# Forgetting attention computed by pairs of heads: forget sums added into the logits, rows normed by the transposition, outputs made by channel

## The chip, the cores and the metric

One core of one Trainium2 chip. The metric is device microseconds of the whole program, of which three runs of the kernel before are shown. Times in the text are microseconds unless ns is said. PE is TensorE, DVE VectorE, ACT ScalarE, POOL GpSimd, SP SyncE.

## What is computed

Two transformer blocks run one after the other on 256 tokens of width 1024. The change touches the second one's mixer, which has two halves: a gated delta rule of 4 heads (dimension 128), and a forgetting attention of 8 heads (dimension 64):

```
def forgetting_attention(q, k, v, log_f):
    scale = d ** -0.5
    c = jnp.cumsum(log_f, axis=1)
    ...
        logits = einsum('bhqd,bhkd->bhqk', q[:, :, q0:q1], k[:, :, :q1]) * scale
        logits = logits + c[:, :, q0:q1, None] - c[:, :, None, :q1]
        logits = where(causal, logits, -inf)
        prob = softmax(logits, axis=-1)
        outs.append(einsum('bhqk,bhkd->bhqd', prob, v[:, :, :q1]))
...
h = h + concatenate([o_g, o_f], axis=-1) @ w_out
```

## The kernel before

Each engine has its own program, written out by hand; the engines wait for each other by counting semaphores, and each runs its instructions strictly in the order of its program. The large products take their weights through a ring of three groups (1 MB each): SP loads one, ACT rounds it (`w_hi`, a CAST of 128x2048), DVE subtracts (`w_lo`), and PE makes three products of the parts. Those products are of type fp32r; the small products of the mixer are fp32, and each shows in the trace as two MATMUL records.

In the stretch of the change PE's program is: six tiles of the delta rule's channels (`gdn_tiles`), between them the sums of its decay and, in four blocks, the **forget sums** (`forget_sums`, lines 2278 to 2280: products with a triangle of ones, which ACT copies to `neg_c`, line 926); transposes of the normed rows `qk_n` (line 1914); two tiles of the attention's q and k (`fox_tiles`); then the inverse of a triangular matrix of 128x128 per head and half of the tokens, by six levels. DVE prepares its first level (lines 1625 and 1626: products of `cT`, a mask `level` and `ident`), `qkT` and `vb`. POOL makes each level's masked copy `cTl` (line 599, `level_of`), and `k_beta` and `k_dec` (line 589).

A level is on PE: 8 products with `cTl` (line 2433), 8 transposes of the inverse, a step of the attention, 8 products (line 2452, or 2450 in the last) for which ACT must have copied the level's first product (`og`) and the transposed inverse (`r`), and then a large product that fills the time until DVE has updated the inverse (line 1688): the tiles `fox_v` (two), `fox` (two more), `z` (two). A **step of the attention** (`FOX_STEPS`) makes the logits of head i (lines 2376 and 2377), transposes the weights of head i - 1 (three transposes, line 1914) and multiplies head i - 2 by v (lines 2394 to 2396). Between these DVE scales the logits and adds `neg_c` (line 1644), POOL masks the two diagonal blocks (line 472), DVE takes the maxima and negates them (lines 1650 and 1651), ACT takes the exponentials with their sums (line 1017) and copies the transposed weights out (line 1024), and DVE divides the output by the sum (lines 1656 and 1659) into `mix`. Behind the levels the four feature tiles of the attention in `mix` are transposed (`mix_pair(0)`, `mix_pair(1)`) and split into high and low parts for the output product `att_out`.

The names `r`, `ps` and `og` are buffers: `ps` is PSUM (8 banks of 512 columns), `r` stands for several.

Of the kernel before, what the change touches and what calls it, by code (L numbers as in the profile page):

```python
# [43 lines left out]
FH, FD = 8, 64  # L44
PLE = 256
LEVELS = (2, 4, 8, 16, 32, 64)

FOX_STEPS = ((1, None), (2, None), (3, 4), (5, 6), (7, 8), (9, None))
# [3 lines left out]
MIX_PAIRS = (2, 3, 0, 1)  # L52
# [82 lines left out]
def two_blocks(nc, I, out):  # L135
# [5 lines left out]
    with ExitStack() as ctx:  # L141
# [20 lines left out]
        for kind, n in (("tr", KD // 2), ("hi", KD), ("hT", KD)):  # L162
            FAMILY[kind] = (("norm1", KD), ("y1", n), ("norm2", n), ("norm3", n), ("mix", KD // 2), ("norm4", n),
                            ("norm5", n))
# [124 lines left out]
        with ExitStack() as b2:  # L289
# [21 lines left out]
            neg_c = sb(b2, "neg_c", [P, FH, T])  # L311
# [17 lines left out]
            fsum = sb(b2, "fsum", [P, 2, 4])  # L329
            og = sb(b2, "og", [P, TT, NB])  # L330
# [128 lines left out]
        def _(pool):  # L459
# [107 lines left out]
            link(pool.memset(level[:], 1.0))  # L567
            for i in range(6):
# [42 lines left out]
            fox_mask(0)  # L611
# [19 lines left out]
        def _(act):  # L631
# [304 lines left out]
            def fox_evac(m):  # L936
                s, j = at["fox"][m], FOX_ORDER[m]
                hi_until(s + 3)
                act.wait_ge(group_used, s + 1)
                act.copy(foxT[:, 2 * j:2 * j + 2, :], ps[:, m if m < 2 else 3, :].rearrange("p (f t) -> p f t", f=2))\  # L940
                    .then_inc(S("fox_T"), 2)
                hi_until(s + 4)
# [18 lines left out]
            fsum_out(0)  # L961
# [6 lines left out]
            fsum_out(1)  # L968
            gdn_mid(4, ahead=False)
            fsum_out(2)  # L970
# [3 lines left out]
            fsum_out(3)  # L974
# [37 lines left out]
            def fox_exp(h):  # L1012
                act.wait_ge(S("fox_max"), h + 1)
                act.wait_ge(S("logit_masked"), 2 * h + 2)
                for t, part in ((0, slice(0, P)), (1, slice(P, 3 * P))):
                    row = logit[:, h % 2, part]
                    act.activation(row, row, ACT.Exp, bias=fsum[:, h % 2, t:t + 1],
                                   accum_out=fsum[:, h % 2, 2 + t:3 + t]).then_inc(S("prob2_ready"), 1)

            def prT_out(h):  # L1020
                act.wait_ge(S("prT_mm"), h + 1)
                if h >= 2:
                    act.wait_ge(S("fox_mm"), h - 1)
                act.copy(prT[:, h % 2, :], ps[:, 1, 0:3 * P]).then_inc(S("prT_ready"), 1)

            def fox_step(i):
                if 1 <= i <= FH:
                    prT_out(i - 1)
                if i < FH:
                    fox_exp(i)  # L1030

            between = (lambda: v_out(1), lambda: fox_evac(2), lambda: fox_evac(3), lambda: z_out(0), lambda: z_out(1), None)
            fox_step(0)
            v_out(0)
            for i in range(len(LEVELS)):
# [8 lines left out]
                fox_step(FOX_STEPS[i][0])  # L1044
                if between[i] is not None:
                    between[i]()
# [1540 lines left out]
```

## Time and profile before

| | us |
|---|---|
| median of 3 runs | 847.24 (845.95 to 849.98) |
| the profiled execution, its own time | 847.14 |
| its span | 845.4 |
| its mean granted clock of PE | 0.983 |

A row of the timeline gives the start from the beginning of the span, the duration, the engine, the line of the kernel, the operation, what it writes and reads, the shapes, how many instructions are merged, and in brackets the idle time of the engine just before and what ended it. PE's records overlap, since a product begins before the last one has drained: the time that one costs is the distance from its start to the next one's start, not its duration.

### The profile page before, as it was taken

The page shows a single profiled execution, that of the slowest core. Times are in us where ns is not written, and L with a number is a line of the kernel's source. Part 1 is how long each engine was busy: PE and PEld are TensorE (multiplying, and loading weights), DVE is VectorE, ACT ScalarE, POOL GpSimd, SP SyncE. Part 2 cuts the span into 40 slices and gives each one's busy share as a digit, 9 for nine tenths or more (in the row PEclk, how much of TensorE's full clock was granted, in tenths as well). Part 3 has the DMA queues.
Part 4 walks back from the last instruction along what each step waited for, and adds up shares of the span by engine and source line. Part 5 has one row for each costly group of instructions (what it writes and reads, how often), then busy time and mean ns, then how long its engine had stood idle before and what let it go on. Part 6 is the DMA issues. An engine that isn't in the chain of part 4 may idle for free. (4 is left out here: it accounts for less than half of the span.)

```text
span 845.4 us, 12696 instructions
## 1 busy us (share of the span) xinstructions
PE 802.2 (95%) x5135; PEld 712.6 (84%) x5135; DVE 512.2 (61%) x686; ACT 385.7 (46%) x523; POOL 99.3 (12%) x166
## 2 busy tenths in 40 slices
PE   4799999999899999999989999999999999999996
PEld 3578777877799999987789988988799999988885
DVE  0474789866675667685477885454464554554354
ACT  2433413444565555524367544546354344333273
POOL 3010221401100000000070314110000000000000
PEclk9998999999899999999989999999999999999998
DMA  9946577722166645586633342311455556545531
GB/s 329 375 129 211 163 257 261 268 82 99 51 200 199 198 160 188 187 282 230 198 90 114 105 145 101 101 51 52 148 188 187 164 196 197 161 165 199 173 100 50
DMA packets 102445, 142.74 MB, mean 169 GB/s; under 512 B 6263, under 2 KB 62080, under 8 KB 102400
## 3 DMA queue, kind: packets, MB, share of 16 engines
q1 hardware_dynamic: 96688, 138.42, 48.7%
q10 hardware_dynamic: 5648, 3.69, 1.6%
q8 instruction: 31, 0.51, 0.2%
q14 instruction: 14, 0.11, 0.0%
q0 software_dynamic: 64, 0.01, 0.0%
HBM read 141.05 MB, written 1.05 MB: 168 GB/s over the span
## 5 line engine op out<-in xcount | busy, mean ns | idle before, releaser
L1791 PE MATMUL ps<-h_hi,w_hi 128*128 128x256 f32 x720 | 204.6, 284 | 0.9 <-DVE w_lo L1176 0.9
L1792 PE MATMUL ps<-h_lo,w_hi 128*128 128x256 f32 x720 | 203.8, 283 | 0.0
L1793 PE MATMUL ps<-h_hi,w_lo 128*128 128x256 f32 x720 | 203.8, 283 | 0.0
L1176 DVE TENSOR_TENSOR w_lo<-raw,w_hi 128x2048 fp32r<-128x2048 f32 (+1 forms) x62 | 137.5, 2225 | 72.8 <-ACT w_hi L641 72.5
L641 ACT CAST w_hi<-raw 128x2048 fp32r<-128x2048 f32 (+1 forms) x62 | 114.8, 1853 | 92.5 <-PE ps L1793 57.4
L1791 PEld LDWEIGHTS ps<-h_hi,w_hi 128*128 128x128 f32 x720 | 138.2, 192 | 1.1 <-DVE w_lo L1176 1.1
L1792 PEld LDWEIGHTS ps<-h_lo,w_hi 128*128 128x128 f32 x720 | 138.2, 192 | 0.0
L1793 PEld LDWEIGHTS ps<-h_hi,w_lo 128*128 128x128 f32 x720 | 138.2, 192 | 0.0
L1184 DVE TENSOR_TENSOR w_lo<-raw,w_hi 128x2048 fp32r<-128x2048 f32 x44 | 100.7, 2289 | 60.6 <-ACT w_hi L649 60.6
L649 ACT CAST w_hi<-raw 128x2048 fp32r<-128x2048 f32 x44 | 83.6, 1899 | 51.2 <-PE ps L1793 51.2
L1791 PE MATMUL ps<-w_hi,h_hi 128*128 128x512 f32 x200 | 81.3, 407 | 2.9 <-DVE r L1401 1.7
L1793 PE MATMUL ps<-w_hi,h_lo 128*128 128x512 f32 x200 | 79.1, 395 | 0.0
L1792 PE MATMUL ps<-w_lo,h_hi 128*128 128x512 f32 x200 | 79.0, 395 | 0.0
L1791 PE MATMUL ps<-w_hi,act_hi 128*128 128x512 f32 x176 | 70.1, 398 | 0.0
L1792 PE MATMUL ps<-w_lo,act_hi 128*128 128x512 f32 x176 | 69.6, 395 | 0.0
L1793 PE MATMUL ps<-w_hi,act_lo 128*128 128x512 f32 x176 | 69.6, 395 | 0.0
L1791 PEld LDWEIGHTS ps<-w_hi,h_hi 128*128 128x128 f32 x200 | 38.1, 191 | 13.0 <-DVE w_lo L1176 2.1
L1793 PEld LDWEIGHTS ps<-w_hi,h_lo 128*128 128x128 f32 x200 | 38.1, 191 | 8.3
L1792 PEld LDWEIGHTS ps<-w_lo,h_hi 128*128 128x128 f32 x200 | 38.2, 191 | 7.3
L1791 PEld LDWEIGHTS ps<-w_hi,act_hi 128*128 128x128 f32 x176 | 33.1, 188 | 8.2 <-issue 0.2
L1792 PEld LDWEIGHTS ps<-w_lo,act_hi 128*128 128x128 f32 x176 | 33.1, 188 | 8.1 <-issue 0.2
L466 POOL TENSOR_SCALAR ss<-ss 128x1 f32<-128x1 f32 x14 | 4.4, 314 | 301.5 <-ACT junk L659 301.3
(383 smaller groups left out, 1283.8 us busy)
## 6 DMA issues: line engine op xcount, KB each, us to landing
raw<-in_ffn_up_w SPq DMA_DIRECT2D x22, 1024.0 KB, 5.1
raw<-in_w_gate_up SPq DMA_DIRECT2D x22, 1024.0 KB, 5.1
raw<-in_ada_w SPq DMA_DIRECT2D x16, 1024.0 KB, 5.3
raw<-in_w_in SPq DMA_DIRECT2D x14, 1024.0 KB, 5.2
raw<-in_m_in_w SPq DMA_DIRECT2D x11, 1024.0 KB, 5.2
raw<-in_ffn_down_w SPq DMA_DIRECT2D x10, 1024.0 KB, 5.1
raw<-in_w_down SPq DMA_DIRECT2D x10, 1024.0 KB, 5.0
raw<-in_m_out_w SPq DMA_DIRECT2D x4, 1024.0 KB, 5.3
```

What stands on the lines that cost most here:

```text
L466: link(pool.tensor_scalar(s, s, ss[:, c0 + TT:c0 + TT + 1], EPS, ALU.add, ALU.add))
L641: act.copy(part_view(w_hi, s), raw_view(split[s])).then_inc(hi_ready, 1)
L649: act.copy(part_view(w_hi, s), raw_view(split[s])).then_inc(hi_ready, 1)
L1176: dve.tensor_tensor(part_view(w_lo, s), raw_view(split[s]), part_view(w_hi, s).bitcast(F32), ALU.subtract).then_inc(lo_ready, 1)
L1184: dve.tensor_tensor(part_view(w_lo, s), raw_view(split[s]), part_view(w_hi, s).bitcast(F32), ALU.subtract).then_inc(lo_ready, 1)
L1791: pe.matmul(dst, l_hi, r_hi, start=first, stop=False)
L1792: pe.matmul(dst, l_hi, r_lo, start=False, stop=False)
L1793: return pe.matmul(dst, l_lo, r_hi, start=False, stop=last)
```

## The change

Two heads are now computed together, and each of the four pairs has these parts:

- **Logits** (`fox_logits`): the forget sums are no longer made beforehand. Into the banks of the pair, PE makes six products of the negated logarithms with triangles of ones (per head one of 256 columns and two of 128), and adds the four products of q and k to them; the two heads lie in the two halves of the partitions, and their products alternate. The scale is put on q when ACT copies it out.
- **Row maxima** (`fox_max`): DVE adds a mask `later` to the diagonal blocks in PSUM, takes the maxima of both heads and negates them. POOL has no mask to make. ACT takes the exponentials from PSUM (`fox_exp`), four per pair.
- **Transposition** (`fox_transpose`): DVE multiplies `ident` by the reciprocal row sums (`fox_diag`, in the buffer `q_exp`, of the pair four blocks of 128), and PE multiplies each block of weights by it: transposed and normed at once, as six fp32 products of 128 columns where there were transposes.
- **Outputs** (`fox_out`): v is the stationary side, so that the output comes by channel (64 partitions per head, 256 tokens); the transposes of the attention's part of `mix` are gone, and ACT and DVE split the result into `fox_hi` and `fox_lo`.

The steps of the pairs are put at other places in the levels. The diff, cut:

```diff
-            neg_c = sb(b2, "neg_c", [P, FH, T])
+            fox_hi = sb(b2, "fox_hi", [P, FP, T], F32R)
+            fox_lo = sb(b2, "fox_lo", [P, FP, T], F32R)
...
+            row_max, row_sum = (fsum[:, i].rearrange("p (t h) -> p t h", t=TT) for i in range(2))
+            row_diag = q_exp[:].rearrange("p (a n) -> p a n", n=P)
+            later = sb(b2, "later", [P, P])
...
+            link(pool.memset(later[:], 0.0))
+            link(keep(later[:], ALU.is_ge, [[-1, P]], 1, fill=NEG))
...
-            def fox_mask(h):
-
-                pool.wait_ge(S("logit_ready"), TT * (h + 1))
-                for c in (0, 2 * P):
-                    keep(logit[:, h % 2, c:c + P], ALU.is_ge, [[-1, P]], 1, fill=NEG).then_inc(S("logit_masked"), 1)
-
             pool.wait_ge(S("cT_full"), TT)
             pool.wait_ge(S("level_ready"), 1)
             level_of(0)
-            fox_mask(0)
             level_of(1)
             by_head(k_beta[:], qk_n[:, 1, 1, :], egc[:, 1, :], "k_beta_ready")
             by_head(k_dec[:], qk_n[:, 1, 0, :], egc[:, 2, :], "k_dec_ready")
-            for i in range(1, FH):
-                fox_mask(i)
-                if i + 1 < len(LEVELS):
-                    level_of(i + 1)
+            for i in range(2, len(LEVELS)):
+                level_of(i)
...
-            def fsum_out(i):
-                act.wait_ge(S("fsum_mm"), i + 1)
-                act.activation(neg_c[:, 2 * i:2 * i + 2, :], ps[:, 7, :].rearrange("p (b t) -> p b t", b=2), ACT.Copy,
-                               scale=-1.0).then_inc(S("neg_c_out"), 1)
...
+            def fox_exp(i):
+                act.wait_ge(S("fox_max"), i + 1)
+                for h in range(2):
+                    for t, part in ((0, slice(0, P)), (1, slice(P, 3 * P))):
+                        act.activation(logit[:, h, part], ps[:, h, part], ACT.Exp, bias=row_max[:, t, h:h + 1],
+                                       accum_out=row_sum[:, t, h:h + 1]).then_inc(S("prob2_ready"), 1)
+
+            def prT_out(i):
+                act.wait_ge(S("prT_mm"), i + 1)
+                act.copy(prT[:], ps[:, 0:2, 0:3 * P]).then_inc(S("prT_ready"), 1)
+
+            def fox_hi_out(i):
+                act.wait_ge(S("fox_mm"), i + 1)
+                act.copy(fox_hi[:, i, :], ps[:, 2, 0:T]).then_inc(S("fox_hi_ready"), 1)
+
+            fox_exp(0)
             v_out(0)
...
+                if i == 0:
+                    prT_out(0)
+                    v_out(1)
+                    fox_exp(1)
+                elif i == 1:
+                    fox_hi_out(0)
+                    prT_out(1)
+                    fox_evac(2)
+                elif i == 2:
+                    fox_hi_out(1)
+                    fox_evac(3)
+                elif i == 3:
+                    fox_exp(2)
+                    z_out(0)
+                elif i == 4:
+                    prT_out(2)
+                    z_out(1)
+                    fox_exp(3)
+                else:
+                    fox_hi_out(2)
+                    prT_out(3)
...
+            def fox_max(i):
+                dve.wait_ge(S("logit_mm"), i + 1)
+                blocks = ps[:, 0:2, 0:3 * P].rearrange("p h (a n) -> p h a n", n=P)[:, :, ::2, :]
+                link(dve.tensor_tensor(blocks, blocks, later[:].unsqueeze(1).unsqueeze(1).to_broadcast([P, 2, 2, P]), ALU.add))
                 for t, part in ((0, slice(0, P)), (1, slice(P, 3 * P))):
-                    dve.scalar_tensor_tensor(logit[:, h % 2, part], ps[:, 0, part], FD ** -0.5,
-                                             neg_c[:, h, 0:(t + 1) * P], ALU.mult, ALU.add).then_inc(S("logit_ready"), 1)
-
-            def fox_max(h):
-                dve.wait_ge(S("logit_masked"), 2 * h + 2)
-                for t, part in ((0, slice(0, P)), (1, slice(P, 3 * P))):
-                    link(dve.tensor_reduce(fsum[:, h % 2, t:t + 1], logit[:, h % 2, part], AX_X, ALU.max))
-                dve.tensor_scalar(fsum[:, h % 2, 0:2], fsum[:, h % 2, 0:2], -1.0, None, ALU.mult).then_inc(S("fox_max"), 1)
-
-            def fox_done(h):
-
-                dve.wait_ge(S("fox_mm"), h + 1)
-                link(dve.reciprocal(fsum[:, h % 2, 2:4], fsum[:, h % 2, 2:4]))
-                for t in range(TT):
-                    c = GH * GD + FD * h
-                    dve.tensor_scalar(mix[:, t, c:c + FD], ps[:, 2, t * FD:(t + 1) * FD], fsum[:, h % 2, 2 + t:3 + t], None,
-                                      ALU.mult).then_inc(S("fox_done"), 1)
-
-            def fox_step(i, update=None):
-
-                if i < FH:
-                    fox_logits(i)
-                if i >= 2:
-                    fox_done(i - 2)
-                if update is not None:
-                    update()
-                if i < FH:
-                    fox_max(i)
-
-            fox_step(0)
+                    link(dve.tensor_reduce(row_max[:, t, :], ps[:, 0:2, part], AX_X, ALU.max))
+                dve.tensor_scalar(fsum[:, 0, :], fsum[:, 0, :], -1.0, None, ALU.mult).then_inc(S("fox_max"), 1)
+
+            def fox_diag(i):
+                dve.wait_ge(S("prob2_ready"), 4 * (i + 1))
+                link(dve.reciprocal(fsum[:, 1, :], fsum[:, 1, :]))
+                if i == 0:
+                    dve.wait_ge(S("q_expT_mm"), 1)
+                dve.tensor_tensor(row_diag, ident[:].unsqueeze(1).to_broadcast([P, 4, P]),
+                                  fsum[:, 1, :].unsqueeze(2).to_broadcast([P, 4, P]), ALU.mult).then_inc(S("row_diag"), 1)
+
+            def fox_lo_out(i):
+                dve.wait_ge(S("fox_hi_ready"), i + 1)
+                lo_part(fox_lo[:, i, :], ps[:, 2, 0:T], fox_hi[:, i, :], "fox_done")
...
+            fox_max(0)
+            fox_diag(0)
+            update(0)
+            lo_until(at["fox_v"][0] + 4)
+            fox_max(1)
+            dve.wait_ge(S("q_exp_ready"), 1)
+            dve.wait_ge(S("k_beta_ready"), 1)
+            dve.wait_ge(S("k_dec_ready"), 1)
+            dve.wait_ge(S("gT_mm"), GH)
+            fox_diag(1)
+            fox_lo_out(0)
+            update(1)
+            lo_until(at["fox"][2] + 3)
+            fox_lo_out(1)
+            update(2)
+            lo_until(at["fox"][3] + 3)
+            fox_max(2)
+            update(3)
+            lo_until(at["z"][0] + 3)
+            fox_diag(2)
+            update(4)
+            lo_until(A0 + 2)
+            fox_max(3)
+            fox_lo_out(2)
+            fox_diag(3)
+            update(5)
...
-            def forget_sums(i):
-
-                if i == 0:
-                    pe.wait_ge(S("sgate_ready"), 2)
-                else:
-                    pe.wait_ge(S("neg_c_out"), i)
-                for b in range(2):
-                    f0, f1 = (lf2[:, t, 2 * i + b:2 * i + b + 1].to_broadcast([P, P]) for t in range(TT))
-                    c = b * T
-                    pe.matmul(ps[:, 7, c:c + P], f0, s_le_t[:], start=True, stop=True)
-                    pe.matmul(ps[:, 7, c + P:c + T], f0, ones[:], start=True, stop=False)
-                    ins = pe.matmul(ps[:, 7, c + P:c + T], f1, s_le_t[:], start=False, stop=True)
-                ins.then_inc(S("fsum_mm"), 1)
...
+            def fox_logits(i):
+                if i == 0:
+                    pe.wait_ge(S("sgate_ready"), 2)
+                    pe.wait_ge(S("prT_ready"), i)
+                if i == FP // 2:
+                for h in range(2):
+                    f0, f1 = (lf2[:, t, 2 * i + h:2 * i + h + 1].to_broadcast([P, P]) for t in range(TT))
+                    pe.matmul(ps[:, h, 0:2 * P], f0, s_le_t[:].unsqueeze(1).to_broadcast([P, 2, P]), start=True, stop=False)
+                    pe.matmul(ps[:, h, 2 * P:3 * P], f0, ones[:], start=False, stop=False)
+                    pe.matmul(ps[:, h, 2 * P:3 * P], f1, s_le_t[:], start=False, stop=False)
+                for t, part, keys in ((0, slice(0, P), slice(0, P)), (1, slice(P, 3 * P), slice(0, T))):
+                    for h in range(2):
+                        row = slice(FD * h, FD * h + FD)
+                        ins = pe.matmul(ps[:, h, part], foxT[row, i, t * P:(t + 1) * P], foxT[row, FP + i, keys],
+                                        start=False, stop=t == 1)
+                ins.then_inc(S("logit_mm"), 1)
+            def fox_transpose(i):
+                pe.wait_ge(S("row_diag"), i + 1)
+                for h in range(2):
+                    for a in range(3):
+                        ins = pe.matmul(ps[:, h, a * P:(a + 1) * P], logit[:, h, a * P:(a + 1) * P],
+                                        row_diag[:, 2 * min(a, 1) + h, :], start=True, stop=True)
+            def fox_out(i):
+                pe.wait_ge(S("prT_ready"), i + 1)
+                if i == 0:
+                    pe.wait_ge(S("fox_done"), i)
+                for s in range(TT):
+                    for h in range(2):
+                        c = slice((2 * i + h) * FD, (2 * i + h + 1) * FD)
+                        ins = pe.matmul(ps[FD * h:FD * h + FD, 2, s * P:T], fox_v[:, s, c], prT[:, h, 2 * P * s:2 * P + s * P],
+                                        start=s == 0, stop=s == 1)
+                ins.then_inc(S("fox_mm"), 1)
+            fox_logits(0)
...
+                if i in (1, 2, 5):
+                    fox_out((0, 1, None, None, 2)[i - 1])
+                if i in (0, 1, 4):
+                    fox_transpose((0, 1, None, None, 2)[i])
+                if i == 3:
+                    fox_logits(2)
...
+                if i in (0, 4):
+                    fox_logits(1 if i == 0 else 3)
+
+            fox_transpose(3)
...
-            mix_pair(0)
-            mix_pair(1)
+            fox_out(3)
```

POOL's program, from the first level's copy on. Before:

```order
L599 TENSOR_TENSOR cTl<-cT,level 128x1024 [waits level_ready,cT_full]
L472 AFFINE_SELECT r<-r 128x128 [waits logit_ready]
L472 AFFINE_SELECT r<-r 128x128
L599 TENSOR_TENSOR cTl<-cT,level 128x1024
L589 TENSOR_TENSOR k_beta<-qk_n,egc 128x512
L589 TENSOR_TENSOR k_dec<-qk_n,egc 128x512
L472 AFFINE_SELECT r<-r 128x128 [waits logit_ready]
```

And in the changed kernel:

```order
L605 TENSOR_TENSOR cTl<-cT,level 128x1024 [waits level_ready,cT_full]
L605 TENSOR_TENSOR cTl<-cT,level 128x1024
L595 TENSOR_TENSOR k_beta<-qk_n,egc 128x512
L595 TENSOR_TENSOR k_dec<-qk_n,egc 128x512
L605 TENSOR_TENSOR cTl<-cT,level 128x1024 [waits xs_mm] x4
```

The second level's copy, `k_beta` and `k_dec` stood behind a wait for the first head's logits; now nothing stands between them and the first level's copy.

PE's program in level 1, between the first product and the second. Before:

```order
L1914 MATMUL ps<-ident,r 128x128 x8
L2376 MATMUL ps<-foxT 128x128 [waits logit_ready]
L2377 MATMUL ps<-foxT 128x256
L1914 MATMUL ps<-ident,r 128x128 [waits prT_ready,prob2_ready]
L1914 MATMUL ps<-ident,r 128x128 x2
L2394 MATMUL ps<-fox_v,r 128x64 [waits fox_v_out,prT_ready]
L2395 MATMUL ps<-fox_v,r 128x64
L2396 MATMUL ps<-fox_v,r 128x64
L2452 MATMUL ps<-og,r 128x128 [waits turned,xs_ready]
```

And in the changed kernel, where the logits of the second pair stand ahead of the level (lines 2343 to 2349 are the last products of level 0):

```order
L2349 MATMUL ps<-foxT 128x256 x2
L2400 MATMUL ps<-r,cTl 128x128 [waits inv_ready,cTl_ready]
L2400 MATMUL ps<-r,cTl 128x128 x3
L2400 MATMUL ps<-r,cTl 128x128 [waits inv_ready]
L2400 MATMUL ps<-r,cTl 128x128 x3
L1898 MATMUL ps<-ident,r 128x128 x8
L2372 MATMUL ps<-r,fox_v 64x256 [waits fox_v_out,prT_ready]
L2372 MATMUL ps<-r,fox_v 64x256
L2372 MATMUL ps<-r,fox_v 64x128 x2
L2358 MATMUL ps<-q_exp,r 128x128 [waits row_diag]
L2358 MATMUL ps<-q_exp,r 128x128 x5
L2424 MATMUL ps<-og,r 128x128 [waits turned,xs_ready]
```

The weights that a step transposes belonged to the head one step (a level or half of one) back; now the pair's logits, maxima, exponentials and reciprocals all lie between the logits at the end of level 0 and the six products of line 2358 in level 1, and PE waits for the last of them (`row_diag`).

## Rows read from the trace of the kernel before

**Rows 1.** The page's part 1: busy us (share of the span), instructions.
```profile
PE 802.2 (95%) x5135; PEld 712.6 (84%) x5135; DVE 512.2 (61%) x686; ACT 385.7 (46%) x523; POOL 99.3 (12%) x166
```

**Rows 2.** Timeline, PE, first block of forget sums (columns as explained above).
```profile
454.93 0.39 PE L2278 MATMUL ps<-s_le_t,lf 128*128 128x128 f32 x2
...
456.19 0.36 PE L1791 MATMUL ps<-h_hi,w_hi 128*128 128x256 f32 x1
```

**Rows 3.** Timeline, end of the normed rows: DVE's last product, PE's transposes of it.
```profile
478.41 0.69 DVE L1579 TENSOR_TENSOR qk_n<-ps,rstd 128x512 f32<-128x512 f32 x1 [0.68 <-POOL rstd L583]
...
479.57 0.38 PE L1914 MATMUL ps<-ident,qk_n 128*128 128x128 f32 x2
```

**Rows 4.** Timeline, PE's idle times over 0.25 us from 499.8 to 581.
```profile
501.77 0.66 PE L1914 MATMUL ps<-ident,r 128*128 128x128 f32 x4 [0.43 <-DVE r L1626]
...
503.06 0.63 PE L1914 MATMUL ps<-ident,q_exp 128*128 128x128 f32 x4 [0.63 <-DVE qkT L1630]
...
504.16 0.50 PE L1791 MATMUL ps<-w_hi,h_hi 128*128 128x512 f32 x1 [0.47 <-DVE vb L1634]
...
545.50 0.46 PE L2376 MATMUL ps<-foxT 64*128 64x128 f32 x2 [0.82 <-ACT foxT L940]
...
580.68 0.57 PE L2463 MATMUL ps<-vb,r 128*128 128x128 f32 x3 [0.87 <-DVE r L1690]
```

**Rows 5.** Timeline, DVE and then POOL, 496 to 511 us.
```profile
496.74 2.92 DVE L1625 TENSOR_TENSOR r<-cT,level 128x512 f32<-128x512 f32 x1
499.70 0.69 DVE L1626 TENSOR_TENSOR r<-ident,r 128x512 f32<-128x512 f32 x1
500.31 0.69 DVE L1625 TENSOR_TENSOR r<-cT,level 128x512 f32<-128x512 f32 x1
...
508.34 1.58 DVE L1651 TENSOR_SCALAR fsum<-fsum 128x2 f32<-128x2 f32 x1
...
496.72 2.40 POOL L599 TENSOR_TENSOR cTl<-cT,level 128x1024 f32<-128x1024 f32 x1 [16.49 <-DVE cT L1619]
...
507.50 2.39 POOL L599 TENSOR_TENSOR cTl<-cT,level 128x1024 f32<-128x1024 f32 x1
509.85 1.04 POOL L589 TENSOR_TENSOR k_beta<-qk_n,egc 128x512 f32<-128x512 f32 x1
```

**Rows 6.** Timeline, PE, level 1 up to the second product.
```profile
520.12 1.95 PE L2433 MATMUL ps<-r,cTl 128*128 128x128 f32 x16
...
521.90 1.04 PE L1914 MATMUL ps<-ident,r 128*128 128x128 f32 x8
...
522.87 0.48 PE L2376 MATMUL ps<-foxT 64*128 64x128 f32 x2
...
523.72 0.55 PE L1914 MATMUL ps<-ident,r 128*128 128x128 f32 x3
...
524.11 0.33 PE L2394 MATMUL ps<-fox_v,r 128*128 128x64 f32 x2
...
524.72 0.33 PE L2452 MATMUL ps<-og,r 128*128 128x128 f32 x1
```

**Rows 7.** Timeline, level 1: ACT's copies, exponentials and cast; DVE's maxima.
```profile
522.59 1.08 ACT L946 COPY r<-ps 128x512 f32<-128x512 f32 x2
...
528.34 0.40 ACT L1017 ACTIVATE r<-r,fsum 128x128 f32<-128x128 f32 x1 [3.56 <-DVE fsum L1651]
...
529.24 1.89 ACT L641 CAST w_hi<-raw 128x2048 fp32r<-128x2048 f32 x1
...
527.37 0.73 DVE L1650 TENSOR_REDUCE fsum<-r 128x1 f32<-128x128 f32 x2
```

**Rows 8.** Timeline, PE: four products of 512 columns into 32 partitions each.
```profile
20.45 1.06 PE L1935 MATMUL ps<-acc,cpad 128*32 128x512 f32 x8
```

**Rows 9.** A long gap of PE; the windows behind it (PEclk third from last).
```profile
427.99 0.79 PE L1904 MATMUL ps<-diag,x 128*128 128x128 f32 x2 [3.09 <-DVE diag L1206]
...
428.00:434.00 6.00, 6.00 (x28) 6.00 (x29) 3.44 (x8) 4.70 (x9) 5.16 (x13) 0.50 0.12 7
```

More of the change, by code:

```diff
@@ L939, in fox_evac @@
                 act.wait_ge(group_used, s + 1)
-                act.copy(foxT[:, 2 * j:2 * j + 2, :], ps[:, m if m < 2 else 3, :].rearrange("p (f t) -> p f t", f=2))\
-                    .then_inc(S("fox_T"), 2)
+                act.activation(foxT[:, 2 * j:2 * j + 2, :], ps[:, m if m < 2 else 3, :].rearrange("p (f t) -> p f t", f=2),
+                               ACT.Copy, scale=FD ** -0.5 if j < 2 else 1.0).then_inc(S("fox_T"), 2)
                 hi_until(s + 4)
@@ L1043, in _ @@
                     bank_out(invT[:, GH * t:GH * (t + 1), :].rearrange("p h t -> p (h t)"), 6 + t, "turned")
-                fox_step(FOX_STEPS[i][0])
-                if between[i] is not None:
-                    between[i]()
-                if FOX_STEPS[i][1] is not None:
-                    fox_step(FOX_STEPS[i][1])
+                if i == 0:
[19 more added lines that the diff above has]
+                    prT_out(3)
             act.wait_ge(S("u_mm"), 1)
@@ L1673, in _ @@
-            fox_step(0)
-            A0 = at["att_out"][0]
-            lo_next = (at["fox_v"][0] + 4, at["fox"][2] + 3, at["fox"][3] + 3, at["z"][0] + 3, A0 + 2, A0 + 2)
-            for i in range(len(LEVELS)):
-                if i == 1:
-                    dve.wait_ge(S("q_exp_ready"), 1)
-                    dve.wait_ge(S("k_beta_ready"), 1)
-                    dve.wait_ge(S("k_dec_ready"), 1)
-                    dve.wait_ge(S("gT_mm"), GH)
-                def update():
-                    for t in range(TT):
-                        dve.wait_ge(S("y_mm"), TT * i + t + 1)
-                        if i < len(LEVELS) - 1:
-                            ins = dve.tensor_tensor(all_heads(inv, t), all_heads(inv, t), bank(6 + t), ALU.subtract)
-                        else:
-                            ins = dve.tensor_tensor(all_heads(invT, t), all_heads(invT, t), bank(4 + t), ALU.subtract)
-                        ins.then_inc(S("inv_ready"), 1)
-                fox_step(FOX_STEPS[i][0], update)
-                if FOX_STEPS[i][1] is not None and i == 4:
-                    fox_step(FOX_STEPS[i][1])
-                lo_until(lo_next[i])
-                if FOX_STEPS[i][1] is not None and i != 4:
-                    fox_step(FOX_STEPS[i][1])
@@ new lines, in fox_lo_out, with update @@
+            def fox_lo_out(i):
+                dve.wait_ge(S("fox_hi_ready"), i + 1)
+                lo_part(fox_lo[:, i, :], ps[:, 2, 0:T], fox_hi[:, i, :], "fox_done")
+            def update(i):
+                for t in range(TT):
+                    dve.wait_ge(S("y_mm"), TT * i + t + 1)
+                    if i < len(LEVELS) - 1:
+                        ins = dve.tensor_tensor(all_heads(inv, t), all_heads(inv, t), bank(6 + t), ALU.subtract)
+                    else:
+                        ins = dve.tensor_tensor(all_heads(invT, t), all_heads(invT, t), bank(4 + t), ALU.subtract)
+                    ins.then_inc(S("inv_ready"), 1)
@@ L1705, in mix_lo @@
[L1705 to L1712 removed]
+                pair, src = slice(2 * i, 2 * i + 2), ps[:, 4 + i, :].rearrange("p (f t) -> p f t", f=2)
+                dve.scalar_tensor_tensor(h_lo[:, pair, :], src, pcol("gdn_norm", 0), h_hi[:, pair, :].bitcast(F32),
+                                         ALU.mult, ALU.subtract).then_inc(S("hT"), 1)
@@ L1713, in _ @@
+            fox_lo_out(3)
             dve.wait_ge(S("u_out"), TT)
@@ L2488, in att_out @@
                 half, n = i // 2, i % 2
-                k0 = 2 * MIX_PAIRS[2 * half]
+                a_hi, a_lo = (h_hi, h_lo) if half else (fox_hi, fox_lo)
                 hi, lo = weights(at["att_out"][0] + i)
                 tok = slice(t * P, (t + 1) * P)
+                if i == 0 and t == 0:
+                    pe.wait_ge(S("fox_done"), FP)
+                    pe.wait_ge(S("z_out"), TT)
                 for kk in range(GH):
-                    if n == 0 and t == 0 and kk % 2 == 0:
-                        pe.wait_ge(S("hT"), base("hT", "mix") + 2 * half + kk // 2 + 1)
-                    ins = mm3(ps[:, OUT_BANKS[n][t], :], (h_hi[:, k0 + kk, tok], h_lo[:, k0 + kk, tok]),
+                    if n == 0 and t == 0 and half and kk % 2 == 0:
+                        pe.wait_ge(S("hT"), base("hT", "mix") + kk // 2 + 1)
+                    ins = mm3(ps[:, OUT_BANKS[n][t], :], (a_hi[:, kk, tok], a_lo[:, kk, tok]),
                               (hi[:, kk, :], lo[:, kk, :]), half == 0 and kk == 0, half == 1 and kk == GH - 1)
```

115 lines of the change are left out of this document (16 added, 99 removed).

## The prediction

> **What bounds the kernel now.** First the page's part 1 [rows 1]: PE is busy for 802.2 of 845.4 us, DVE for 512.2, ACT for 385.7, POOL for 99.3. So work taken from ACT, DVE or POOL is worth nothing in itself; what counts is PE's own work and PE's waits. Then PE's timeline around the change. From 454.93 to 600 its records follow each other without a gap but for the waits of [rows 4]: 0.43, 0.63 and 0.47 around 502 to 504, where DVE prepares the inverse's first level, then 0.82 at 545.50 for ACT's `foxT` and 0.87 at 580.68 for DVE's last update. The reader is to see that PE hardly waits in the six levels, and that the two places where it does are where other engines' chains end. Last the timelines of DVE, POOL and ACT there [rows 3, 5, 7]: they give the lengths of the chains that the change moves closer to PE. The profiled execution took 847.14, the median of the runs 847.24; the sum below is made against 847.14. I count a difference of over 0.5% (4.2 us) as one that a measurement can tell.
>
> **1. The forget sums leave the channel tiles: -0.5.** One block runs from 454.93 to 456.19 [rows 2]: 1.26 for six fp32 products of 128 columns, 0.21 each; four blocks are 5.0 us of PE, and PE needs them no more there. But behind the last tile PE transposes `qk_n`, and it starts that at 479.57, while DVE's product ends at 478.41 + 0.69 = 479.10 [rows 3]. DVE's chain there is held by POOL's `rstd` (0.68 of waiting), not by PE. So PE can come only 0.47 earlier, and the other 4.5 turn into a wait for `qk_n`. Ends: 0 and -5.0 (if the chain began earlier too); I take -0.5, since the row shows a wait for POOL ahead of it.
>
> **2. The first pair's logits: 0.** The pair needs forget sums of eight times 128 columns, 8 x 0.21 = 1.7, and four products of q and k. One head's two cost 0.85 (522.87 to 523.72) [rows 6]. The two heads lie in different rows of the array. No row shows such products; the nearest are four products into different 32 columns of it, which took 1.06 in all for what would be 16 x 0.21 = 3.4 one after another [rows 8], so they ran beside each other. I take the same here: 0.85 for both heads, 2.55 for a pair; the other end is 1.7 and 3.4. For rows the Trainium skill says the same ("TensorE: Matmul & The Clock Gate", Part 3: Packing small matmuls): products in different row groups run at the same time; by it a pair costs 2.55, and no run here shows it yet. The first pair's additional 1.7 lies where PE waits 1.53 already [rows 4], and where term 3 adds to the wait: nothing on the path.
>
> **3. POOL and DVE meet ahead of the levels: +4.3.** The order rows show that POOL's second level copy, `k_beta` and `k_dec` now follow the first copy at once. POOL's copy takes 2.39 and `k_beta` 1.04; `k_dec` has the same shape: 4.47 in all [rows 5]. That falls on DVE's three products for the first level (lines 1626, 1625, 1626, now 1619, 1618, 1619). What do they do to each other? DVE's first product of line 1625 began at 496.74, 0.02 behind POOL's copy at 496.72, and took 2.92 where the next one took 0.69; it ended 0.54 behind POOL's end. At 508.34, under POOL's next copy (507.50 to 509.89), a product of two columns took 1.58 and ended at 509.92. So a DVE operation that starts behind POOL's waits for POOL's end and then runs. With three POOL operations in a row and three products of DVE, one of POOL's goes ahead of each, and the last product ends 4.47 later, less the 0.2 of POOL's own hand-overs: 4.3. `k_beta` and `k_dec` are the same operation as the copy, so I take the copy's row for them; the ends are 2.4 (only the copy does it) and 4.5, and 0 if none did. The Trainium skill has a rule for it ("SBUF — State Buffer", Who interferes with whom): the two engines share a port pair, and the one that comes second is blocked for the whole of the other's operation, if DVE's has two inputs in SBUF. By it all three block, which gives 4.3; the trace agrees with it in the 2.92. Behind those products stand `qkT` and `vb` on DVE, and PE's transposes and the first `fox_v` tile wait for all: the tile begins at 504.16 - 0.5 + 4.3 = 508.0.
>
> **4. The levels: PE's work +0.65.** Before: seven heads' logits at 0.85, eight times three transposes at 0.39, eight outputs at 0.61 [rows 6]: 13.95. After: three pairs' logits at 2.55, four times six transposing products (the forget block's row, 1.26 [rows 2]), three outputs. An output is two products of 256 and two of 128 columns in two halves of the columns; beside each other they take three times 0.21, 0.63, else 1.26; I take 0.63 [rows 8]. Together 7.65 + 5.04 + 1.89 = 14.6.
>
> **5. A wait in level 1: +3.9.** The order rows show the second pair's logits at the end of level 0 and their transposition in level 1, ahead of the level's second product. Between lie: DVE's mask (like a 128x512 product, 0.69), the maxima of both heads (0.73 for one [rows 7], here some 1.15), their scaling (some 0.2), ACT's four exponentials (528.34 to 529.24 is one head: 0.90, so 1.8), DVE's reciprocals and `fox_diag` (0.9), and some 0.4 of hand-overs: 5.1. PE's cover is the level's first product 1.78, eight transposes 0.97 [rows 6] and the output 0.63: 3.4. That leaves 1.7. But POOL's next level copy starts at the end of the first product, 1.78 behind the logits, and DVE's scaling at about 0.1 + 0.69 + 1.15 = 1.95: just behind it, as at 508.34. Then it waits for POOL's end, 1.78 + 2.39 = 4.17, which is 2.2 more: 3.9 in all. Ends: 0 (shorter maxima) and 3.9; I take 3.9. Behind the waiting PE stand the level's second product, and DVE's update. The two pairs that come later have a large tile between logits and transposition, so no wait.
>
> **6. A wait in level 5: +2.3.** ACT's exponentials of the last pair stand ahead of the copies of the transposed inverse, for which the level's second product waits. Mask, maxima and scaling 2.05, exponentials 1.8, two copies 1.08 [rows 7], hand-overs 0.8: 5.7 against a cover of 3.4. Ends: 0, if ACT comes to the exponentials early, and 3.
>
> **7. Level 2: +0.6.** ACT copies the weights of the second pair late, after the wait of term 5, and still has two `foxT` halves and a cast of 1.89 [rows 7] to do before it comes to the level's first copies. Ends: 0 and 1.9.
>
> **8. Waits that go: -1.7.** Those for `foxT` (0.82) and for the last update (0.87) [rows 4], since both chains now end while PE is occupied or late. Ends: 0 and -1.7.
>
> **9. Behind the levels: -0.35.** Eight transposes of `mix` (0.97 [rows 6]) give way to one output (0.63). POOL's masks, DVE's scaling of the logits and ACT's copies of forget sums go too, at nothing: PE did not wait for them [rows 4].
>
> Sum: -0.5 + 4.3 + 0.65 + 3.9 + 2.3 + 0.6 - 1.7 - 0.35 = **+9.2**.
>
> **10. The clock: +1.7.** At 427.99 PE had waited 3.09, and in the six microseconds from there the granted clock was 0.50, 1.2 GHz [rows 9]: half of six, 3.0, lost. The new waits ahead of the `fox_v` tile and in level 1 are as long. Ends: 0 and 6 (both). I count something over one half of one such drop. In all 847.14 + 9.2 + 1.7 = **858.0**.
>
> **Rivals.**
> - **Faster: PE bounds everywhere.** The work on PE falls by 5.0 + 0.35 and rises by 1.7 + 0.65: -3.0; if all five waits of [rows 4] vanish too (3.2), -6.2: 840.9. It decides if the first `fox_v` tile begins before 500. For it speaks PE's 95%; against it that DVE's chain has only 0.47 of margin [rows 3]. Chance 0.07.
> - **POOL doesn't hold DVE.** Without term 3, and with 1.7 in term 5: 9.2 - 4.3 - 2.2 = +2.7, no clock drop: 849.8. For it: what `k_beta` and `k_dec` do to DVE no row shows, and an operation could slip in between two of POOL's. Against: the 2.92 and the 1.58, both of which end within 0.6 of POOL's end. Chance 0.12.
> - **DVE's scaling comes first in level 1**, or isn't held at all: term 5 is 1.7, and 855.8; without a clock drop 854.1. A change of 0.15 in the maxima decides. By the Trainium skill (the same section) the scaling, with one input in SBUF, would be held only in a two-port mode of DVE's; the 1.58 shows that such a one is held here. Chance 0.20.
> - **The halves of rows run one after another**, and both waits cost clock: 0.85 more for each of three pairs, and 2.5 of clock: 863. Chance 0.15.
>
> **How the numbers follow.** The forecast's own case has 0.46, with 855 to 861. Slower by over 0.5% are this one, the third and the fourth: 0.81; within 0.5% the second, 0.12; faster the first, 0.07. The range leaves out the first and the outer ends of the second and fourth: 850.5 to 863.5.
>
> **What would show it.** Line 1619 and line 1618 of DVE at 2 to 3 us where they took 0.69, POOL's three operations beside them, and the first `fox_v` tile at 508 (term 3). A wait of PE for `row_diag` of 1.7 or 3.9 in level 1, with DVE's scaling (line 1638) short or as long as POOL's copy. A wait of PE for the transposed inverse in level 5. Logits of line 2349 that start in pairs, or not. A granted clock of 0.5 behind a gap. The prediction is wrong if PE's waits from 500 to 600 come to less than about 5 us.

## The result, and the profile after

The changed kernel takes 857.34 us (median of 4 runs, 854.77 to 859.16) where the kernel before takes 847.66 (4 runs): the ratio is 1.012, with an interval of 1.0095 to 1.0144. The forecast was 858.0 with 850.5 to 863.5. Slower, then, and by about the amount forecast. The profiled execution took 858.37, with a span of 856.6. Its busy time, against [rows 1]:

```profile
PE 806.0 (94%) x5135; PEld 715.4 (84%) x5135; DVE 509.9 (60%) x649; ACT 383.5 (45%) x517; POOL 97.0 (11%) x152
```

PE is busy for only 3.8 longer while the span grew by 11.2: most of it is waiting. Where it went shows best in stretches between marks of PE's program (starts of the first decay sum, of the transposes of `qk_n`, of the products with `gT`, of the first `fox_v` tile, of level 0, of the products with `vb` behind the levels, of the output product, of the next norm):

| from ... to | before | after | difference | terms of the forecast |
|---|---|---|---|---|
| decay sums ... `qk_n` | 27.09 | 26.23 | -0.86 | 1: -0.5 |
| `qk_n` ... `gT` products | 9.87 | 10.82 | +0.95 | none |
| ... first `fox_v` tile | 14.72 | 18.74 | +4.02 | 3: +4.3 |
| that tile | 5.58 | 7.56 | +1.98 | 10: +1.7 |
| the six levels | 70.94 | 76.07 | +5.13 | 4 to 8: +5.75 |
| ... output product | 6.27 | 6.32 | +0.05 | 9: -0.35 |
| ... next norm | 26.38 | 26.54 | +0.16 | |
| ... end of the span | 232.07 | 232.85 | +0.78 | none |

That is 12.2, less 1.0 by which this execution happened to be early at the first mark. The medians lie 9.7 apart, the two profiled executions 11.2.

Ahead of the levels, DVE and POOL (timeline; what answers to [rows 5]):

```profile
496.23 2.92 DVE L1618 TENSOR_TENSOR r<-cT,level 128x512 f32<-128x512 f32 x1
499.19 2.73 DVE L1619 TENSOR_TENSOR r<-ident,r 128x512 f32<-128x512 f32 x1
501.83 1.52 DVE L1618 TENSOR_TENSOR r<-cT,level 128x512 f32<-128x512 f32 x1
503.39 1.41 DVE L1619 TENSOR_TENSOR r<-ident,r 128x512 f32<-128x512 f32 x1
...
496.21 5.16 POOL L605 TENSOR_TENSOR cTl<-cT,level 128x1024 f32<-128x1024 f32 x2 [17.44 <-DVE cT L1612]
501.32 1.49 POOL L595 TENSOR_TENSOR k_beta<-qk_n,egc 128x512 f32<-128x512 f32 x1
502.78 1.48 POOL L595 TENSOR_TENSOR k_dec<-qk_n,egc 128x512 f32<-128x512 f32 x1
```

Three DVE products of 0.69 now take 2.73, 1.52 and 1.41, together 3.6 longer, with POOL's copies, `k_beta` and `k_dec` running beside them. POOL's operations are longer too: 1.49 and 1.48 where `k_beta` took 1.04. DVE's last three products end 0.54 or 0.55 behind the end of the POOL operation beside them, and `k_beta` and `k_dec` end some 0.9 behind the end of the DVE product beside them: the two engines take turns, and each waits for the other.

PE's waits (timeline; what answers to [rows 3, 4]), with the rows behind two of them:

```profile
477.70 3.43 PE L1898 MATMUL ps<-ident,qk_n 128*128 128x128 f32 x16 [3.71 <-DVE qk_n L1572]
...
504.86 1.12 PE L1898 MATMUL ps<-ident,r 128*128 128x128 f32 x4 [2.24 <-DVE r L1619]
...
507.26 0.80 PE L1775 MATMUL ps<-w_hi,h_hi 128*128 128x512 f32 x1
...
532.99 0.49 PE L2358 MATMUL ps<-q_exp,r 128*128 128x128 f32 x2 [1.37 <-DVE q_exp L1645]
...
546.22 2.02 PE L2424 MATMUL ps<-og,r 128*128 128x128 f32 x16 [0.63 <-ACT r L938]
...
586.06 3.29 PE L2422 MATMUL ps<-r,og 128*128 128x128 f32 x16 [1.83 <-ACT r L938]
```

The waits are those of terms 1, 3, 5, 7 and 6, in this order; 0.28 and 0.17 at 501.97 and 506.15 belong to the second one. Those of [rows 4] at `foxT` and at the last update are gone. The 16 transposes of `qk_n` last 3.43 where they lasted 1.91 before, without a wait ahead of them:

```profile
479.57 1.91 PE L1914 MATMUL ps<-ident,qk_n 128*128 128x128 f32 x16
```

The 16 products of level 5 last 3.29, where those of level 2 above last 2.02. That is the clock, in the windows (PEclk third from last):

```profile
477.70:480.90 3.20, 3.20 (x16) 3.20 (x17) 3.06 (x7) 0.79 (x3) 1.04 (x1) 0.52 0.00 0
507.30:514.80 7.50, 7.50 (x24) 6.02 (x25) 4.87 (x7) 3.56 (x10) 0.00 (x0) 0.72 0.42 142
586.10:589.10 3.00, 3.00 (x16) 3.00 (x17) 1.80 (x4) 0.58 (x2) 0.00 (x0) 0.58 0.03 5
```

Behind each of the three longest waits (3.71, the 2.7 ahead of the tile, 1.83) the mean granted clock is 0.52, 0.72 and 0.58: all or a part of the stretch ran at 1.2 GHz, where the tile of before had 1.00. Level 1, where the forecast weighed POOL's copy against DVE's scaling:

```profile
529.93 0.17 DVE L1638 TENSOR_SCALAR fsum<-fsum 128x4 f32<-128x4 f32 x1
...
530.03 2.36 POOL L605 TENSOR_TENSOR cTl<-cT,level 128x1024 f32<-128x1024 f32 x1 [10.81 <-PE ps L2400]
...
527.04 0.93 PE L2349 MATMUL ps<-foxT 64*128 64x128 f32 x8
527.89 2.05 PE L2400 MATMUL ps<-r,cTl 128*128 128x128 f32 x16
```

DVE's scaling (line 1638) began 0.10 ahead of POOL and took 0.17. The four products of q and k (eight records at line 2349) cost 527.89 - 527.04 = 0.85, what one head's two cost before [rows 6]: the two halves of the rows do run side by side.

### The profile page after: what moved, and what is told of

It is laid out like the page before. It is cut to its first block and busy times, and to the rows that moved or that the text cites. A ratio compares the mean times of both kernels' runs of the same rounds, so it can differ in the third digit from the quotient of the medians.

```text
span 856.6 us, 12593 instructions
## 1 busy us (share of the span) xinstructions
PE 806.0 (94%) x5135; PEld 715.4 (84%) x5135; DVE 509.9 (60%) x649; ACT 383.5 (45%) x517; POOL 97.0 (11%) x152
## 3 DMA queue, kind: packets, MB, share of 16 engines
q10 hardware_dynamic: 5648, 3.69, 1.6%
## 5 line engine op out<-in xcount | busy, mean ns | idle before, releaser
L1775 PE MATMUL ps<-w_hi,h_hi 128*128 128x512 f32 x184 | 75.4, 410 | 2.2 <-DVE r L1394 1.4
L1776 PE MATMUL ps<-w_lo,h_hi 128*128 128x512 f32 x184 | 73.1, 398 | 0.0
L1777 PE MATMUL ps<-w_hi,h_lo 128*128 128x512 f32 x184 | 73.1, 397 | 0.0
L1775 PEld LDWEIGHTS ps<-w_hi,h_hi 128*128 128x128 f32 x184 | 35.4, 192 | 12.1 <-DVE w_lo L1169 1.8
L1777 PEld LDWEIGHTS ps<-w_hi,h_lo 128*128 128x128 f32 x184 | 35.4, 192 | 7.8
L1776 PEld LDWEIGHTS ps<-w_lo,h_hi 128*128 128x128 f32 x184 | 35.5, 193 | 7.0
L1777 PEld LDWEIGHTS ps<-w_hi,act_lo 128*128 128x128 f32 x176 | 33.1, 188 | 8.0
```

The source lines that it names most:

```text
L1775: pe.matmul(dst, l_hi, r_hi, start=first, stop=False)
L1776: pe.matmul(dst, l_hi, r_lo, start=False, stop=False)
L1777: return pe.matmul(dst, l_lo, r_hi, start=False, stop=last)
```

## The experiments

The ratios are to the kernel before on the same chip and in the same rounds; a reference for all is the changed kernel's 1.012.

**POOL's order.** First the second level copy, `k_beta` and `k_dec` behind DVE's first level:

```diff
             level_of(0)
+            pool.wait_ge(S("inv_ready"), TT)
             level_of(1)
```

> The changed kernel, with POOL's second level copy, k_beta and k_dec behind a wait for the first level of the inverse. Theory (a POOL operation that reads SBUF holds up DVE's products of two SBUF operands): DVE's lines 1619, 1618, 1619 fall from 2.73, 1.52 and 1.41 to 0.69 each, the first fox_v tile begins 3.5 earlier and keeps the full clock (2.0 more): about 5.5 less than the changed kernel, 851.8, ratio to before 1.005. Rival (DVE or PE is late there for another reason): the three durations may fall, but the tile begins no earlier, 857.

Measured: 852.18, ratio 1.0062 (1.0037 to 1.0086). DVE, and POOL behind its wait (timeline):

```profile
495.47 2.91 DVE L1619 TENSOR_TENSOR r<-cT,level 128x512 f32<-128x512 f32 x1
498.41 0.69 DVE L1620 TENSOR_TENSOR r<-ident,r 128x512 f32<-128x512 f32 x1
499.02 0.69 DVE L1619 TENSOR_TENSOR r<-cT,level 128x512 f32<-128x512 f32 x1
499.74 0.69 DVE L1620 TENSOR_TENSOR r<-ident,r 128x512 f32<-128x512 f32 x1
502.74 2.28 DVE L1170 TENSOR_TENSOR w_lo<-raw,w_hi 128x2048 fp32r<-128x2048 f32 x1
...
502.83 3.10 POOL L595 TENSOR_TENSOR k_beta<-qk_n,egc 128x512 f32<-128x512 f32 x1
```

The other three products are back at 0.69, the stretch ahead of the tile falls from 18.74 to 15.13, the tile from 7.56 to 5.60. The theory holds, and nearly to the size. The last row shows the other direction: `k_beta`, begun 0.09 behind DVE's `w_lo` (two operands in SBUF, 2.28), takes 3.10 instead of 1.04, and ends 0.91 behind it. The first product, beside the first copy, still takes 2.91. So the wait was put ahead of `level_of(0)` too:

> As the last one, but the first level copy waits too, so DVE's first product (2.92 in both kernels) is free as well. Theory: all four products at 0.69, which takes DVE off the path, and PE's own logits set the start of the tile: some 0.7 less than with the last one, 851.1. Rival (what holds DVE's first product is not POOL, but its own operands): it stays at 2.92, and the time equals that of the last one.

Measured: 851.70, ratio 1.0050 (1.0028 to 1.0073), not to be told from the last one by its time, but by its trace:

```profile
499.11 0.69 DVE L1619 TENSOR_TENSOR r<-cT,level 128x512 f32<-128x512 f32 x1
499.83 0.69 DVE L1620 TENSOR_TENSOR r<-ident,r 128x512 f32<-128x512 f32 x1
...
508.36 0.46 DVE L1639 TENSOR_SCALAR fsum<-fsum 128x4 f32<-128x4 f32 x1
...
502.02 6.78 POOL L605 TENSOR_TENSOR cTl<-cT,level 128x1024 f32<-128x1024 f32 x2 [20.57 <-DVE r L1620]
```

The first product takes 0.69: it was POOL, in the kernel before as well. PE's wait ahead of the tile is gone, and the stretch is 14.38. DVE's scaling of four columns, begun under POOL's second copy, took 0.46 instead of 0.17 and ended at 508.82, 0.02 behind POOL's end (502.02 + 6.78): the mechanism of term 5 exists; in the changed kernel's level 1 the scaling was only just early enough.

The mirror: the kernel before, with POOL in the changed kernel's order and nothing else:

```diff
             level_of(0)
-            fox_mask(0)
             level_of(1)
...
+            fox_mask(0)
```

> The kernel before, with nothing changed but POOL's order: the second level copy, k_beta and k_dec ahead of the first head's mask, as the changed kernel has them. Theory: DVE's lines 1626, 1625, 1626 grow by 3.7 together, PE waits that much longer ahead of the first fox_v tile and loses some 2 us of clock behind it: 853.4, ratio 1.007. Rival (the other work of the changed kernel sets that wait): no difference from before, ratio 1.000.

Measured: 852.20, ratio 1.0063 (1.0042 to 1.0084). DVE and PE (timeline):

```profile
497.79 2.72 DVE L1626 TENSOR_TENSOR r<-ident,r 128x512 f32<-128x512 f32 x1
...
500.57 1.12 PE L1914 MATMUL ps<-ident,r 128*128 128x128 f32 x4 [1.73 <-DVE r L1626]
...
503.46 0.90 PE L1914 MATMUL ps<-ident,r 128*128 128x128 f32 x3 [1.78 <-DVE r L1626]
```

The order of POOL alone makes half of the change's loss, in a kernel that has nothing else of the change: its stretch ahead of the tile is 18.32 (14.72 before).

**The forget sums.** The changed kernel with the four blocks put back on PE:

> The changed kernel with the four blocks of forget sums put back among the channel tiles, 5.0 us of PE's work, whose results nobody reads. Theory (PE waits there for DVE's normed rows anyhow, 3.71, and loses 1.5 of clock behind the wait): the transposes of qk_n come 0.9 later, the clock behind them stays full: 0 to 1 less than the changed kernel, 856.7. Rival (PE's work counts): 5 more, 862.

Measured: 856.83, ratio 1.0109 (1.0081 to 1.0137). The transposes of `qk_n` no longer wait, and last 1.97:

```profile
480.16 1.97 PE L1898 MATMUL ps<-ident,qk_n 128*128 128x128 f32 x16
```

So 5.0 us of PE's work cost nothing: in the changed kernel they are a wait.

**The logits ahead of the large tiles.** In levels 0 and 4 (PE's part of the edit; DVE's maxima, ACT's exponentials and two of its casts move with it):

```diff
+                if i in (0, 4):
+                    fox_logits(1 if i == 0 else 3)
                 if between[i] is not None:
                     between[i]()
-                if i in (0, 4):
-                    fox_logits(1 if i == 0 else 3)
```

> The changed kernel with the logits of the second and fourth pair ahead of the large tile that they stood behind, DVE's maxima and ACT's exponentials moved with them. Theory (PE's waits in levels 1 and 5, 1.37 and 1.83, are the chain from logits to transposing products with too little of PE's work beside it): both waits go, 3.2 less than the changed kernel, 853.8; with the clock kept behind level 5 up to 4.4 less. Rival (DVE's or ACT's other work, w_lo and the casts, is what is late there): the waits come back at the large tiles or the level's first product, and the time stays at 857.

Measured: 855.51, ratio 1.0092 (1.0068 to 1.0117). Half a miss: the wait of level 1 is gone, that of level 5 fell from 1.83 to 1.30 only, and the levels from 76.07 to 72.47 (the clock of level 5 included):

```profile
530.72 1.49 PE L2360 MATMUL ps<-q_exp,r 128*128 128x128 f32 x11
...
583.26 0.91 PE L2424 MATMUL ps<-r,og 128*128 128x128 f32 x6 [1.30 <-ACT r L938]
```

What was left stood on ACT, as the later run shows: in this edit the last exponentials stood behind a cast, and another cast ahead of the level's copies.

> All of POOL's copies behind DVE's first level, and the logits of the second and fourth pair ahead. If the two causes are apart from each other, their gains add: 5.3 and 3.2 less than 857, 848.5, ratio to before 1.002. If one hides the other: 851.

Measured: 849.31, ratio 1.0018 (1.0000 to 1.0036). The two gains add.

**The wait for `qk_n`.** The attention's first tile moved ahead of it (PE's part of the edit; ACT's copy of that tile moves ahead of those of `gT`):

```diff
+            fox_tiles(0)
             pe.wait_ge(S("tok_out"), 4)
...
-            fox_tiles(0)
```

> The changed kernel with the first of the attention's tiles of q and k (5.8 of PE's work that needs no normed rows) ahead of the transposes of qk_n. Theory (PE waits 3.71 there for DVE, and loses 1.5 of clock behind it): the wait is covered; less some 0.9 of a new wait for gT, whose copies then have no tile beside them: 4.3 less, 852.7. Rival (the weights of that tile, or DVE's chain behind it, are late): the wait moves to the tile or to the first level's products, 857.

Measured: 858.35, ratio 1.0126 (1.0096 to 1.0157). The theory fell; the rival is right, and names the place:

```profile
480.47 0.58 PE L1775 MATMUL ps<-h_hi,w_hi 128*128 128x256 f32 x1 [6.56 <-DVE r L1529]
```

The tile writes the bank that DVE's convolution products (line 1529) still read, and DVE makes these behind `qk_n`: PE waits 6.56 instead of 3.71.

> As the last one, and the attention's first tile ahead of the transposes of qk_n. If all three causes add: 857 - 5.3 - 3.2 - 4.3 = 844.2, ratio to before 0.997. If DVE's chain ahead of the levels takes over once the tile is moved: 848.

Measured: 855.56, ratio 1.0091 (1.0065 to 1.0116): the same wait (6.55) eats what the other two edits give. The chain to `qk_n` itself was the thing to shorten: all four sums of squares on DVE, then the four products; all four roots on POOL, then its two masks.

```diff
-                for i in (first, first + 1):
+                for i in range(4):
                     c = SS["l2"] + GH * i
...
-                if i < 2:
+            for i in range(2):
                     pool.wait_ge(S("dec_exp"), i + 1)
```

> The changed kernel, with the chain to qk_n shortened: DVE makes all four sums of squares before the four products, and POOL its four roots before the two masks of decT. Theory (PE's wait of 3.71 ahead of the transposes of qk_n is that chain): qk_n is done some 2.3 earlier, the rest of the wait costs less clock: 2.3 to 3.8 less than the changed kernel, 854. Rival (after the last run with the tile moved: DVE's convolution products, which stand behind qk_n, or gT's copies, are late anyhow): the time comes back by the first level, 857.

Measured: 856.79, ratio 1.0103 (1.0079 to 1.0127):

```profile
479.78 1.97 PE L1897 MATMUL ps<-ident,qk_n 128*128 128x128 f32 x16 [1.77 <-DVE qk_n L1572]
```

The wait fell from 3.71 to 1.77 and the clock stayed full. By the stretches `qk_n` comes 1.0 earlier than in the changed kernel's profile and the products behind it another 0.5. The forecast was 2.3. But this execution had waited 0.90 more for ACT further ahead; in the two kernels below with late casts, without and with this edit, `qk_n` comes 26.25 and 24.31 behind the first decay sum, 1.94 earlier. The 2.08 that PE waits for DVE's first level stays (POOL's order is the changed kernel's here). The time alone can't tell it from the changed kernel.

**All together.** Exponentials ahead of the cast, and two casts behind the copies of levels 2 and 5, on top of POOL's order and the logits ahead:

> POOL's copies behind DVE's first level, the logits of the second and fourth pair ahead, as before; and the last pair's exponentials ahead of ACT's cast, two casts behind the copies of levels 2 and 5. Theory (the 1.31 and 0.63 that PE still waits in levels 5 and 2 are ACT's queue, a cast of 1.9 each): both go, 849.3 less 1.9 is 847.4, ratio to before 0.9995. Rival: a late cast holds the weights' ring, and the wait comes back at a large tile: ratio 1.002 or more.

Measured: 849.47, ratio 1.0030 (1.0010 to 1.0051). The waits in levels 2 and 5 are gone and the levels take 71.10 (72.49 without it), with a new wait of 0.47 for DVE's last update. The time doesn't show it: the expected 0.9995 lies outside the interval, and the rival's 1.002 or more takes in most of it. But the rival's reason, a wait that comes back at a large tile, isn't in the trace either; from the first decay sum to the next norm this execution takes 160.98 where the one without the edit takes 163.54, 1.4 of it in the levels. Why the runs show no gain stays open.

> The last one with the shortened chain to qk_n as well. If all four causes add: 847.4 less 2.3 to 3.8 is 844.3, ratio 0.996: faster than both kernels. If the chain ahead of the first level takes over: 847.

Measured: 844.77, ratio 0.9987 (0.9967 to 1.0007): 3.6 us or so below the last one, and no longer to be told from the kernel before. That it is faster than both kernels, as expected, is not shown. Then the kernel before with one line:

```diff
+            pool.wait_ge(S("inv_ready"), TT)
             level_of(0)
             fox_mask(0)
```

> The kernel before, with POOL's first level copy behind DVE's first level, as in the run with all copies behind. Theory: DVE's line 1625 falls from 2.92 to 0.69 here too, and the three waits of PE ahead of the first fox_v tile (0.43, 0.63, 0.47) go: 1.5 less, ratio 0.998. Rival (PE's own work sets it): 1.000.

Measured: 844.05, ratio 0.9965 (0.9949 to 0.9981), the one version that is surely faster than both kernels:

```profile
495.05 0.69 DVE L1626 TENSOR_TENSOR r<-cT,level 128x512 f32<-128x512 f32 x1
...
497.72 1.28 DVE L1631 TENSOR_TENSOR qkT<-ps,decT 128x512 f32<-128x512 f32 x2
498.91 1.28 DVE L1635 TENSOR_TENSOR vb<-ps,beta 128x512 f32<-128x512 f32 x2
...
497.97 2.38 POOL L599 TENSOR_TENSOR cTl<-cT,level 128x1024 f32<-128x1024 f32 x1 [19.44 <-DVE r L1627]
...
541.60 0.46 PE L2377 MATMUL ps<-foxT 64*128 64x128 f32 x2 [0.82 <-ACT foxT L941]
```

All four products take 0.68 or 0.69 (the first was 2.92 [rows 5]), the stretch ahead of the tile is 12.54 (14.72), and the waits at `foxT` and the last update stay as in [rows 4].

The stretches of the decisive kernels, in us:

| | `qk_n` ... `gT` | ... tile | the tile | the levels | decay sums ... next norm |
|---|---|---|---|---|---|
| before | 9.87 | 14.72 | 5.58 | 70.94 | 160.85 |
| after | 10.82 | 18.74 | 7.56 | 76.07 | 172.28 |
| POOL late (all) | 11.00 | 14.38 | 5.58 | 74.61 | 165.55 |
| and logits ahead | 11.01 | 14.39 | 5.56 | 72.49 | 163.54 |
| and late casts, norms first | 10.28 | 14.50 | 5.57 | 71.10 | 158.71 |
| before, POOL late | 9.87 | 12.54 | 5.54 | 70.98 | 158.73 |

## Why the prediction was right

**Term 1 (-0.5): right**, -0.86 in the profiled execution. In two later profiles (POOL late, and with the logits ahead), whose kernels are the same up to there, the stretch took 27.11 and 27.21, no less than before, with waits of 0.87 and 0.95 for ACT that the first one lacks. The run with the sums put back shows that the rest became a wait.

**Term 2 (0): right in the changed kernel**, since DVE was later still. It is not free as such: with POOL out of the way the stretch ahead of the tile is 14.4 to 14.5 with the pair's logits and 12.54 with one head's, so they cost 1.9 once their cover is gone.

**Term 3 (+4.3): right in mechanism, a little large**: 3.6, shown from both sides (the order undone in one kernel, 18.74 to 15.13; done alone in the other, 14.72 to 18.32). The other 0.4 of the stretch's 4.02 lies ahead of DVE's first product. The term carries the tile's clock with it, and together they are about half of the loss.

**Term 4 (+0.65): too small.** A pair's logits cost 2.70 (525.19 to 527.89), six transposing products 1.34, an output 0.87 with its drain (0.80 where no wait follows), against 2.55, 1.26 and 0.63: 16.1 in all, +2.1. The row of the outputs was the worst choice: these four products in two halves of the columns gain less from lying beside each other than those of [rows 8] do.

**Term 5 (+3.9): the step that failed in size.** PE waits 1.37. The place and the chain were right: 5.10 from the end of the logits to the transposing products (527.89 to 532.99), against a cover of 3.73 where the forecast had 3.4. What failed is the 2.2 added for POOL's hold: the scaling came 0.10 ahead of POOL's copy. This was the third rival's condition, and the forecast had called it a matter of 0.15.

**Terms 6 and 7 (+2.3, +0.6): right**, 1.83 and 0.63. **Term 8 (-1.7): right.** Terms 4 to 8 as measured make 4.2, and the levels grew by 3.7 where no clock was lost in them (74.61 against 70.94); 0.5 of it is not explained.

**Term 9 (-0.35): not seen**, +0.05 and +0.16. The output that comes in place of the eight transposes costs 0.80 where they cost 0.88.

**Term 10 (+1.7): too small.** In the profiled execution the clock cost 1.5 behind `qk_n`, 2.0 in the tile and 1.5 in level 5 (76.07 against the 74.61 that the levels took in five other kernels with the same waits): 5.0. The forecast counted the new waits of terms 3 and 5, and forgot that term 1 makes the longest wait of all. Nor is the price fixed: behind the late DVE products the tile took between 6.10 and 7.56 in the profiles of five kernels, so that its 1.98 comes near 1.7 is luck. This and term 5 cancel, by luck too: the total is better than its terms.

What no term foresaw is 0.78 at the end of the span. It lies behind the last operation of any engine (3.1 before, 3.9 after), in all versions of the changed kernel and in none of the kernel before. The longest of the four transfers of `out` takes 3.1 to 3.5 there from issue to landing, and 2.3 in every version of the kernel before; why it does stays open.

One reading was incomplete: between 454.93 and 600 PE also waits 0.41 for ACT's `gT` at 489.44, which [rows 4] begin too late to show; no term rests on it. The forecast's own sign held: the waits of PE from 500 to 600 come to 6.5, and not to less than 5.

The first rival (faster, PE bounds everywhere) fell with the first `fox_v` tile at 507.26, the second (POOL doesn't hold DVE) with the first experiment, and the fourth with line 2349. The third rival's condition came true; its sum, 855.8, came out low because terms 4 and 10 were too small.

## What to carry to other kernels

Work taken from the busiest engine is worth what that engine does not wait for behind it: 5 us of PE's products went, and PE stood still in their place and lost clock on top. When a program is reordered, look at every engine's queue for operations that now run beside another engine's: here a wait that nobody needed any more was what had kept POOL's copies away from DVE. Adding one wait, at a better place, gained 0.35% in the old kernel; rearranging the whole attention lost 1.2%.

## What the runs showed of the hardware

POOL and DVE held each other up in both directions where both read two operands in SBUF: a DVE product of 0.69 took up to 2.92 beside a POOL copy, and a POOL product of 1.04 took 3.10 beside a DVE subtraction of 2.28. DVE's products with one operand in PSUM were not held: `qkT` and `vb` took 1.28 each beside POOL's copy in the last run, and 1.28 and 1.27 in the kernel before, where POOL stood idle. The rule of the Trainium skill ("SBUF — State Buffer", Who interferes with whom), that the one that comes second is blocked for the whole of the other's operation, agrees with the ends of these rows. By that section an operation with one input in SBUF is held only in a two-port mode, which a TENSOR_SCALAR may enter. DVE's scaling of four columns is one, and was held (0.46 instead of 0.17) to 0.02 behind POOL's end; no run here shows its mode.

The price of a wait in clock differs between executions of nearly the same program: behind 3.71 of waiting the transposes of `qk_n` took 3.43 in the changed kernel's profile, and behind 3.69 they took 1.97 in that of the kernel with the logits ahead. Of six profiles with such a wait, five show 3.16 to 3.43 and one 1.97. A single profile therefore can't price the clock to better than 1.5 per such wait.
